# Causal convolution of the 32 new tokens moved from VectorE to GpSimd, with two scalings folded away

## What was changed

The eight instructions of the convolution go from VectorE's program to GpSimd's, at the same step of ORDER. The last of them becomes a plain addition of half the bias (cbh, made once at the start by one small VectorE operation on 128x8). Before, the last one also doubled the sum and added the whole bias, tanh scaled it by 0.5, and a further VectorE instruction halved it again ahead of the SiLU product; these scalings are gone.

```diff
@@ -794,6 +794,7 @@
         bmz = sb("bmz", [128, 4], F32)
         mhalf = sb("mhalf", [128, 4], F32)
         cwb = sb("cwb", [128, 8], F32)
+        cbh = sb("cbh", [128, 8], F32)
         EBM = sb("EBM", [128, 8 * 2 * 128], BF16)
         EBS3 = sb("EBS3", [128, 8 * 16], BF16)
         EBSn = sb("EBSn", [16, 8 * 16], BF16)
@@ -1395,8 +1396,8 @@
                                        scale=0.5).then_inc(*tick("a_thg", key, ends=[room(s)]))
                 elif kind == "fu" and s[2][0] == "m":
                     if sm:
-                        W.wait_ge(*at("d_tap", (key, 7)))
-                        act.activation(out=THs, in_=scr[:, 0:256], func=AF.Tanh, scale=0.5).then_inc(*tick("a_th", key))
+                        W.wait_ge(*at("o_tap", (key, 7)))
+                        act.activation(out=THs, in_=scr[:, 0:256], func=AF.Tanh).then_inc(*tick("a_th", key))
                         continue
                     th, ca = THN[key] % 2, ZN[key] % 3
                     W.wait_ge(*at("d_tap", (key, 2)))
@@ -1480,6 +1481,7 @@
             W.wait_ge(*at("d_set", "cw"))
             dve.tensor_tensor(out=cwb[:].unsqueeze(2), in0=bfm[:, 0:8].unsqueeze(2), in1=v3(cw, 8)[:, :, 3:4], op=ALU.mult) \
                 .then_inc(*tick("d_set", "cwb"))
+            dve.tensor_scalar(out=cbh[:], in0=cb, scalar1=0.5, scalar2=None, op0=ALU.mult)
             W.wait_ge(*at("d_set", "cwb"))
             dve.scalar_tensor_tensor(out=cwb[:], in0=cb, scalar=0.5, in1=cwb[:], op0=ALU.mult, op1=ALU.add) \
                 .then_inc(*tick("d_set", "small"))
@@ -1579,29 +1581,11 @@
                             W.wait_ge(*at("o_vu", (t - 2, 3))); W.wait_ge(*at("o_Cf", (t - 2, 3))); W.wait_ge(*at("d_den", ((t - 2, 3), 1)))
                         dve.tensor_scalar(out=gcv[:, p, :], in0=bank(s)[:, 0:48], scalar1=1e17, scalar2=None, op0=ALU.min) \
                             .then_inc(*tick("d_gc", key, ends=[room(s)]))
-                elif kind == "ft" and s[2][0] == "m" and sm:
-                    W.wait_ge(*at("a_z", key)); W.wait_ge(*at("d_sz", 0)); W.wait_ge(*at("d_xs", (0, 2)))
-                    w4 = v3(cw, 8)
-
-                    def tap(jt):
-                        return w4[:, :, jt:jt + 1].unsqueeze(3).to_broadcast([128, 8, 2, 16])
-                    dve.tensor_tensor(out=CAs, in0=zsv[:, :, :, 0:16], in1=tap(0), op=ALU.mult).then_inc(*tick("d_tap", (key, 0)))
-                    for jt in range(1, 4):
-                        dve.tensor_tensor(out=tps, in0=zsv[:, :, :, jt:jt + 16], in1=tap(jt), op=ALU.mult) \
-                            .then_inc(*tick("d_tap", (key, 2 * jt - 1)))
-                        W.wait_ge(*at("d_tap", (key, 2 * jt - 1)))
-                        dve.tensor_tensor(out=CAs, in0=CAs, in1=tps, op=ALU.add).then_inc(*tick("d_tap", (key, 2 * jt)))
-                        W.wait_ge(*at("d_tap", (key, 2 * jt)))
-                    dve.scalar_tensor_tensor(out=v3(scr[:, 0:256], 8), in0=v3(scr[:, 0:256], 8), scalar=2.0, in1=bc(cb, [128, 8, 32], 2),
-                                             op0=ALU.mult, op1=ALU.add).then_inc(*tick("d_tap", (key, 7)))
                 elif kind == "fu" and s[2][0] == "m" and sm:
-                    W.wait_ge(*at("a_th", key)); W.wait_ge(*at("o_set", "all"))
-                    dve.tensor_scalar(out=scr[:, 0:256], in0=scr[:, 0:256], scalar1=0.5, scalar2=None, op0=ALU.mult) \
-                        .then_inc(*tick("d_set", "sh"))
-                    W.wait_ge(*at("d_set", "sh"))
+                    W.wait_ge(*at("a_th", key)); W.wait_ge(*at("o_set", "all")); W.wait_ge(*at("o_tap", (key, 7)))
                     dve.scalar_tensor_tensor(out=qks, in0=THs, scalar=1.0, in1=scr[:, 0:256],
                                              op0=ALU.add, op1=ALU.mult).then_inc(*tick("d_qk", (t, 7)))
-                elif kind == "ft" and s[2][0] == "m":
+                elif kind == "ft" and s[2][0] == "m" and not sm:
                     ch, z = QCH[s[2]] + s[3], ZN[key] % 2
                     W.wait_ge(*at("a_z", key)); W.wait_ge(*at("a_ca", key)); W.wait_ge(*at("o_zi", key if t else ZK[z]))
                     acc = CA[ZN[key] % 3][:, 0:512]
@@ -1894,6 +1878,21 @@
                             W.wait_ge(*at("o_zi", (t - 1,) + key[1:]))
                         pool.tensor_copy(out=zhv[:, (t + 1) % 2, ch, 0:3], in_=zr[z][:, 512:515]) \
                             .then_inc(*tick("o_zo", (t, ch), ends=[(f"zr{z}", key)]))
+                elif kind == "ft" and s[2][0] == "m" and sm:
+                    W.wait_ge(*at("a_z", key)); W.wait_ge(*at("d_sz", 0)); W.wait_ge(*at("d_xs", (0, 2))); W.wait_ge(*at("d_set", "small"))
+                    w4 = v3(cw, 8)
+
+                    def tap(jt):
+                        return w4[:, :, jt:jt + 1].unsqueeze(3).to_broadcast([128, 8, 2, 16])
+                    pool.tensor_tensor(out=CAs, in0=zsv[:, :, :, 0:16], in1=tap(0), op=ALU.mult).then_inc(*tick("o_tap", (key, 0)))
+                    for jt in range(1, 4):
+                        pool.tensor_tensor(out=tps, in0=zsv[:, :, :, jt:jt + 16], in1=tap(jt), op=ALU.mult) \
+                            .then_inc(*tick("o_tap", (key, 2 * jt - 1)))
+                        W.wait_ge(*at("o_tap", (key, 2 * jt - 1)))
+                        pool.tensor_tensor(out=CAs, in0=CAs, in1=tps, op=ALU.add).then_inc(*tick("o_tap", (key, 2 * jt)))
+                        W.wait_ge(*at("o_tap", (key, 2 * jt)))
+                    pool.tensor_tensor(out=v3(scr[:, 0:256], 8), in0=v3(scr[:, 0:256], 8), in1=bc(cbh[:, :], [128, 8, 32], 2),
+                                      op=ALU.add).then_inc(*tick("o_tap", (key, 7)))
                 elif kind == "ko":
                     W.wait_ge(*at("d_k", (t, 3)))
                     pool.dma_start(out=k_s if sm else k_p[T.subs[0]["b"]], in_=mixT[:, 816:944] if sm else KTr[:, T.slot * 2048:(T.slot + 1) * 2048]) \
```

## What the kernel has to compute

```python
def causal_conv(u, buf, w, b):
    T = u.shape[1]
    full = jnp.concatenate([buf.astype(u.dtype), u], axis=1)
    out = b + sum(full[:, j:j + T] * w[j] for j in range(CONV_WIDTH))
    return out, full[:, full.shape[1] - (CONV_WIDTH - 1):]

def mlstm_branch(mq, mk, mv, mo, mi, mf, conv_buf, C0, n0, m0, conv_w, conv_b, m_head_g):
    ...
    qk, conv_new = causal_conv(jnp.concatenate([mq, mk], axis=-1), conv_buf, conv_w, conv_b)
    q, k = jnp.split(jax.nn.silu(qk), 2, axis=-1)
    ...
```

## The kernel as it stood

| what | value |
|---|---|
| time, median of 3 runs (lowest to highest) | 1233.44 us (1231.65 to 1234.82) |
| profiled execution: its own time, span of its slowest core | 1233.1 us, 1231.6 us |
| spans of the 8 cores | 1226.6 to 1231.6 us |
| busy: TensorE / VectorE / ScalarE / GpSimd | 96% / 70% / 61% / 27% |
| stretch 62 to 92 us (30 us): TensorE / VectorE / ScalarE / GpSimd busy | 24.65 / 23.27 / 20.47 / 7.39 us |
| 128x512 f32 addition on GpSimd (L1970), mean | 1293 ns |
| weight load into the ring from GpSimd, issue to landing, median | 10.5 us |

### Its profile

The page is one execution under the profiler, slowest core; times in us unless marked ns, Lnnn a source line. Parts: engine busy times, 40 slices in busy tenths (PEclk is TensorE's granted clock), DMA queues, the critical chain, the costliest instruction groups (busy, mean ns, idle before and its releaser), DMA issues.

```text
span 1231.6 us, 29206 instructions; the slowest of 8 cores (1226.6 to 1231.6 us)
## 1 busy us (share of the span) xinstructions
PE 1180.6 (96%) x8674; PEld 599.5 (49%) x8674; DVE 865.1 (70%) x1687; ACT 753.1 (61%) x1561; POOL 327.1 (27%) x556
## 2 busy tenths in 40 slices
PE   4789999999999999999999999999999999999998
PEld 2344555454444554445544454445544455445553
DVE  4778878546885679836897478846797468875535
ACT  4766866646666576566665475666656667667430
POOL 4224432443211322123221222123221222131313
PEclk9988999999999999999999999999999999999999
DMA  9996996997756557574645656465654646466473
GB/s 189 199 227 141 212 192 156 195 268 187 223 164 182 161 154 217 159 227 140 196 155 172 205 146 212 132 191 156 187 174 150 181 130 212 148 217 197 138 233 117
DMA packets 117639, 222.91 MB, mean 181 GB/s; under 512 B 13984, under 2 KB 15792, under 8 KB 117232
## 3 DMA queue, kind: packets, MB, share of 16 engines
q1 hardware_dynamic: 102000, 192.98, 51.1%
q0 software_dynamic: 14736, 26.80, 14.1%
q10 hardware_dynamic: 752, 1.27, 0.4%
HBM read 205.47 MB, written 40.17 MB: 199 GB/s over the span
## 4 chain that ended last, share of the span: by engine, by line
PE 75%; DVE 13%; issue 6%; ACT 3%; DMA 1%; DVEq 1%; POOL 0%; POOLq 0%; SPq 0%; ACTq 0%
PE ps_B L1060 40%; PE ps_B L1236 9%; PE ps_B L1070 8%; PE ps_B L1248 6%; DVE sb_CA L1611 5%; PE ps_B L1161 3%; PE ps_B L1177 2%; DVE sb_qkT L1621 2%; PE ps_B L1043 1%; PE ps_B L1081 1%; DMA sb_scr<-x_p 1%; PE ps_B L1119 1%; DVEq L746 1%; PE ps_B L1224 1%; DVE sb_ybuf L1834 1%
## 5 line engine op out<-in xcount | busy, mean ns | idle before, releaser
L1060 PE MATMUL ps_B<-sb_hT,sb_ring 128*128 128x512 bf16 x2816 | 662.8, 383 | 2.7 <-DVE sb_hT L1522 1.5
L1060 PEld LDWEIGHTS ps_B<-sb_hT,sb_ring 128*128 128x128 bf16 x2816 | 265.0, 99 | 303.2 <-issue 16.4
L1454 ACT ACTIVATE sb_PT<-ps_B 128x512 bf16<-128x512 f32 x280 | 149.4, 601 | 63.5 <-PE ps_B L1161 59.0
L1611 DVE SCALAR_TENSOR_TENSOR sb_CA<-sb_zr,sb_cpack,sb_CA 128x512 f32<-128x512 bf16 x192 | 149.8, 780 | 21.6 <-POOL sb_zr L1882 6.3
L1970 POOL TENSOR_TENSOR sb_mixT<-sb_scr 128x512 bf16<-128x512 f32 x60 | 77.6, 1293 | 228.2 <-DVE sb_scr L1827 199.0
L1394 ACT ACTIVATE sb_thg<-ps_B,sb_bfm_h 128x512 bf16<-128x512 f32 x120 | 82.5, 694 | 67.0 <-PE ps_B L1060 64.2
L1070 PE MATMUL ps_B<-sb_ring,sb_hT 128*128 128x512 bf16 x512 | 121.6, 381 | 1.2 <-DVE sb_hT L1522 1.1
L1248 PE MATMUL ps_B<-sb_ring,sb_mixT 128*128 128x512 bf16 x512 | 120.0, 379 | 1.9 <-POOL sb_mixT L1970 0.9
L1827 DVE SCALAR_TENSOR_TENSOR sb_scr<-sb_thg,ps_B 128x512 f32<-128x512 bf16 x116 | 76.4, 683 | 37.0 <-PE ps_B L1236 33.9
L1936 POOL TENSOR_TENSOR sb_rho<-sb_wcol,sb_mhalf 128x4 f32<-128x4 f32 (+1 forms) x34 | 41.4, 1217 | 208.4 <-DVE sb_wcol L1746 189.0
L1361 ACT ACTIVATE sb_qsq<-ps_B,sb_cpack 128x512 bf16<-128x512 f32 x64 | 43.8, 685 | 62.6 <-PE ps_B L1060 62.4
(11 more groups left out here) (262 smaller groups left out, 1747.0 us busy)
## 6 DMA issues: line engine op xcount, KB each, us to landing
sb_ring<-wscr SPq DMA_DIRECT2D x460, 256.0 KB, 3.8
sb_ring<-w_all POOLq DMA_DIRECT2D x84, 256.0 KB, 10.5
wscr<-sb_ring SPq DMA_DIRECT2D x68, 256.0 KB, 7.7
sb_xin<-x_p SPq DMA_DIRECT2D x30, 512.0 KB, 5.0
sb_ybuf<-x_p SPq DMA_DIRECT2D x56, 256.0 KB, 4.0
y_p<-sb_ybuf SPq DMA_DIRECT2D x56, 256.0 KB, 2.9
v_p<-sb_stage SPq DMA_DIRECT2D x8, 256.0 KB, 2.9
k_p<-sb_KTr POOLq DMA_DIRECT2D x2, 1024.0 KB, 5.9
```

What stands on the lines that cost most here:

```text
L1060: i = pe.matmul(tokens(bank(s)[:, 0:NT], t), lhsT=wv[:, kc, :], rhs=hT_of(t, kc), start=(kc == 0), stop=(kc == 7))
L1454: act.activation(out=PT[:, o:o + 512], in_=bank(s, n)[:, :], func=AF.Exp, scale=0.125) \
L1611: dve.scalar_tensor_tensor(out=acc, in0=zr[z][:, jt:jt + 512], scalar=cw[:, ch * 4 + jt:ch * 4 + jt + 1], in1=acc, op0=ALU.mult, op1=ALU.a ...
```

## On the chip

Run time stayed within half a per cent, up by 0.3%.

| | kernel before | changed kernel |
|---|---|---|
| time, median of 7 runs | 1232.57 us | 1237.07 us (1235.12 to 1239.55) |
| ratio, 95% interval | | 1.003 (1.0019 to 1.0040) |
| profiled execution: its own time, slowest core's span | 1233.1 us, 1231.6 us | 1235.12 us, 1233.6 us |

The account below looks back on a forecast made before the run. TensorE, busy 96%, has gaps from 62 to 92 us, where waits run mostly through VectorE. VectorE's 4.2 us would go in waiting and the transposes lose about 1 us: 1234.3 us, range 1230.5 to 1238.5 us.

Parts of the forecast that it names:

- The path: From 62 to 92 us: late convolution delays ScalarE's tanh and sum of squares, GpSimd's root, VectorE's scaling, TensorE's transposes; about 1 us.
- a loss of about 1 us: At TensorE's transposes at 80.66 us: L1507 would start near 80.4 us, not 79.45 us.
- The length of the chain on GpSimd: Eight 256-element instructions behind weight load 27: 0.55 to 0.65 us each, 0.15 us between dependent ones, about 6 us.
- predicted delay of 3.5 us at the tanh: ScalarE's in-order tanh waits for the convolution ending near 76.2 us, before near 72.75 us; about 3.5 us later.
- VectorE's gain: Eight VectorE instructions, some 3.9 us, and a halving of about 0.3 us removed; later work reached about 4.2 us sooner.
- wait for the root: VectorE, ahead by 4 us, would still wait for GpSimd's root, ending near 80.4 us in place of 76.9 us.
- The next weight load: Weight load 28 on GpSimd goes out about 4 us later; its weights are used over 10 us after it would land.
- later stages: Beyond the stretch of about 15 us near the start, the rest of the kernel would see nothing of the change.
- the likeliest case: Whole kernel's time within 0.3% of the time before; chance 0.63.
- the slower one: Whole kernel slower by over 0.3%; chance 0.24.
- The slower tail: GpSimd's convolution takes 1 us per instruction, which would put the transposes 4 us later.

## Afterwards

### Why the prediction was right, and what it mis-sized

The main cause: the changed kernel is 4 us slower (ratio 1.003, interval 1.0019 to 1.0040; 1237.07 against 1232.57 us) because ScalarE takes its work in order, and the sum of squares for the next tile of prompt tokens (tile 1) stands in its program behind the new tokens' tanh, which now waits 5.6 us for the slower convolution on GpSimd. With the tanh alone held by a wait on TensorE, and nothing else changed, the kernel before lost 0.22% (0.09 to 0.35%), 3.4 us in the mean span of its cores; with the tanh's step moved behind the sum of squares and GpSimd as busy as ever, the changed kernel came back to 0.9997 of the time before.

**The path.** The prediction followed a delay through ScalarE's tanh and sum of squares, the root on GpSimd, the scaling on VectorE and the transposes on TensorE, and said that the end of it would be a loss of about 1 us. That chain is what the profile after shows, link by link, with waits of 5.6, 2.1, 2.5 and 3.1 us. The sizes of its terms did not hold.

**The length of the chain on GpSimd was mis-sized.** It was put at 0.55 to 0.65 us an instruction and 6 us in all. It took 8.1 us (70.39 to 78.53 us). The first three took 0.64, 0.63 and 0.73 us, near the estimate; the five beside VectorE's multiply-adds of 128x512 and what followed them took 0.97 to 1.17 us, and the mean was 0.92 us. The estimate had been scaled from a row of the kernel before, 1.06 us for 516 elements at 84.29 us. VectorE was busy beside that row too, but with instructions that read one of their two inputs from PSUM (ps_B):

```profile
83.60 1.20 DVE L1522 TENSOR_TENSOR sb_hT<-ps_B,sb_cpack 128x1024 bf16<-128x1024 bf16 x1
...
84.73 0.67 DVE L1706 TENSOR_TENSOR sb_va<-ps_B,sb_btm 128x512 bf16<-128x512 f32 x1
```

The multiply-adds beside the convolution read their tensors from SBUF. In the kernel before with a second, unread convolution on GpSimd, where VectorE ran its own small convolution beside it, GpSimd's eight took 0.62 to 0.73 us each and 6.1 us in all: the estimate held there, and VectorE was the one slowed. The longer chain is most of the step from a predicted delay of 3.5 us at the tanh to the measured 5.7 us, and with it the delay of the first transposes came to 2.45 us in place of about 1 us.

Some of that delay was won back on the way. Before, the two instructions of the root took 0.56 and 0.90 us with VectorE busy beside them; in the changed kernel VectorE was waiting for them, and they took 0.18 and 0.57 us. By the mean over the cores the root ended 2.8 us after the sum of squares started before, 2.2 us after the change.

**VectorE's gain was mis-sized as well.** It was to reach its later work about 4.2 us sooner. It did the SiLU product no sooner: on core 1 it came free of its work ahead of it at 79.07 us, where it had been 78.68 us. The 3.9 us that the convolution had taken, and a little more, went in 2.1 us of waiting for ScalarE (a wait that had been hidden behind the convolution), 0.8 us on two products of 128x128 that took 0.66 and 0.68 us in place of 0.28 and 0.29 us, 0.5 us around the three multiply-adds and 0.4 us on a copy (0.59 for 0.17 us), all beside GpSimd, and some 0.2 us on the last gate product (0.92 for 0.69 us). That it would then wait for the root was right: 2.5 us.

The Trainium skill, page "SBUF — State Buffer", sections "SBUF: two separate sides" and "Who interferes with whom", says that a VectorE instruction with two SBUF inputs and a GpSimd instruction that reads SBUF exclude each other, the one that starts first holding the shared ports for its whole length. The trace agrees in the main: the 128x128 products with two SBUF inputs stretched, while the multiplication of one PSUM input at 76.56 us kept its 0.74 us with GpSimd busy beside it. A product with two SBUF inputs that started with GpSimd's last addition (77.37 and 77.36 us) kept its 0.68 us, and the addition took 1.17 us. One row differs: with the second, unread convolution an addition on VectorE took 1.73 us although its row starts at 70.20 us, ahead of GpSimd's first at 70.42 us, which kept its 0.64 us; there it was not the one that started first that kept its time. The copy that stretched has one input and is no instance of the case of two.

**The clock was not in the sum.** The forecast of 1 us counted the stand alone. On core 1, behind a stand of 3.1 us, the next group of eight matmuls ran at a granted clock of 0.56 and took 3.37 us in place of 1.89; on the eight cores it took 2.82 to 3.58 us. This brought the mean delay to 4.04 us at tile 1's next transposes, some 14 us later. With the tanh's step moved behind the sum of squares, TensorE stood 1.00 to 1.83 us and the group took 1.89 us on every core. Such a stand did not always bring the low clock: with the second, unread convolution TensorE stood 2.3 to 3.2 us for VectorE, and the group behind it ran slow on three of the eight cores (2.44 to 3.52 us) and took 1.89 us on the other five.

**The next weight load.** The one that GpSimd issues behind the convolution was to go out 4 us later and to keep nothing waiting. It went out at 78.47 us on core 1, 6.4 us later than in the kernel before (72.11), and nothing waited for it: no wait of TensorE on a weight load is found between 60 and 150 us on that core. That nothing would wait for it held; only its lateness was put too low.

**What was left of the loss.** The prediction said that later stages would see nothing of the change. Most of the loss stayed: it was 3.3 us at tile 0's first attention scores, near 131 us, and about 3.1 us in the mean span (1232.7 us over the runs, against 1229.6 us in the profiled execution of the kernel before). The profile of a single core can hide it: core 1 spans 1231.6 us before and 1231.7 us after, since before it ran two other groups at a low clock from 109 to 115 us (3.59 and 2.72 us for 1.89 each).

The forecast of 1234.3 us was thus 2.8 us under the measured median, inside its range of 1230.5 to 1238.5 us, with the likeliest case (within 0.3%) and the slower one on either side of a ratio of 1.003. Its sum gave a loss of about 1 us where about 4 us were lost, so the path was right and the number was held by the width of the range, not by the sum. The slower tail that it named, instructions of 1 us on GpSimd and transposes 4 us later, is near what happened on GpSimd (0.92 us), but the first transposes came 2.45 us later, and only the slow group brought the delay to 4 us.

What stays open: why the group behind the transposes ran slow on all eight cores in the changed kernel and with the tanh held (stands of 2.34 to 3.80 us), and only on some behind like stands elsewhere; and whether the changed kernel with its convolution moved ahead of the weight load in ORDER could gain. As it was run, it took 1.001 of the time before (0.9999 to 1.0022), and on three cores a later stretch grew by 2 to 4 us; on these ScalarE waited 1.33 to 2.65 us for a small table. It was not tried with the table loaded earlier.

### What to carry to other kernels

Before work is moved from a loaded engine to an idle one, look at who consumes it: in a kernel whose engines walk a fixed order, a result that comes later blocks everything behind its consumer, and moving the consumer's step down the order can give back the whole loss. Estimate an instruction on GpSimd from a row in which VectorE ran the same kind of work beside it as it will there, with its inputs in the same memories, and allow for VectorE's instructions with two SBUF inputs to stretch too. When a delay leaves TensorE standing for some 3 us, look whether the next group ran at the low clock, and count that with it.

### What the runs showed of the hardware that was not expected

- GpSimd and VectorE stretched each other, and which of them lost time depended on the work beside it. 128x256 float32 additions on GpSimd took 0.72 to 0.73 us beside VectorE's small convolution and 0.99 to 1.06 us beside its 128x512 multiply-adds and products; one VectorE addition of 0.42 us took 1.73 us when GpSimd's first two instructions ran beside it.
- Two engines with chains of dependent instructions of the same kind fell into step: with the convolution on both, VectorE's took 6.7 us in place of 3.9 us, and GpSimd's 6.1 us.
- In the run that held the tanh and in the changed kernel, stands of TensorE of 2.34 to 3.80 us were followed on all eight cores by a group of 2.77 to 3.58 us in place of 1.89 us (granted clock 0.61 and 0.56 where it was read). Behind stands of 2.3 to 3.2 us in the run with the unread convolution this was so on three cores of eight.
